# Loading the next tile's input only when its slot is free, and another order of the stages in a hybrid encoder step

## What was changed

The position of the stages and of the fills in ORDER changes (11 fill steps in an iteration, as before). The load of the next tile is tried at the head of an iteration and after each FILL, and is issued once no fill step of the group that holds the slot is queued. If it hasn't been issued when the tile's own norm1 is reached, the queue is drained there and the load is issued.

```diff
-    ORDER = ["F.norm1", "B.init", "B.qk_tr", "FILL1", "F.xnT", "B.scores0", "B.scores1", "FILL1", "F.kvq",
-             "B.hgrn_a", "FILL1", "B.pv0", "B.pv1", "FILL2", "B.hgrn_o", "FILL2", "F.qf", "F.gates1", "B.mixT",
-             "FILL1", "F.gates2", "B.oproj", "FILL2", "F.gates3", "F.vg", "FILL1", "F.gates4", "B.hn2T"]
+    ORDER = ["B.init", "B.qk_tr", "FILL2", "B.scores0", "B.scores1", "FILL2", "B.hgrn_a", "FILL1", "F.norm1",
+             "B.pv0", "B.pv1", "FILL1", "F.xnT", "F.kvq", "B.hgrn_o", "FILL2", "F.qf", "F.gates1", "B.mixT",
+             "FILL1", "F.gates2", "B.oproj", "FILL1", "F.gates3", "F.vg", "FILL1", "F.gates4", "B.hn2T"]
...
-    load_x(tiles[0])
+    def slot_free(tl):
+        g = tl["grp"]
+        if g is None or g < 2:
+            return True
+        return not any(tag[0] <= g - 2 for tag, _ in fillq)
+
+    def try_prefetch(tl):
+        if tl is not None and not tl.get("loaded") and slot_free(tl):
+            load_x(tl)
+            tl["loaded"] = True
+
+    def ensure_loaded(tl):
+        if not tl.get("loaded"):
+            if tl["grp"] is not None and tl["grp"] >= 2:
+                drain_through(tl["grp"] - 2, ("A", "B", "F2", "fin"))
+            load_x(tl)
+            tl["loaded"] = True
+
     for i in range(len(tiles) + 1):
-        if i + 1 < len(tiles):
-            nt_ = tiles[i + 1]
-            if nt_["grp"] is not None and nt_["grp"] >= 2:
-                drain_through(nt_["grp"] - 2, ("A", "B", "F2", "fin"))
-            load_x(nt_)
+        nxt = tiles[i + 1] if i + 1 < len(tiles) else None
+        if i == 0:
+            ensure_loaded(tiles[0])
+        try_prefetch(nxt)
...
         for name in ORDER:
             if name.startswith("FILL"):
                 pop_fill(int(name[4:]))
+                try_prefetch(nxt)
                 continue
+            if name == "F.norm1" and ft is not None:
+                ensure_loaded(ft)
```

## The program it belongs to

```python
for l in range(DEPTH):                      # DEPTH = 1, D_MODEL = 1024, D_FF = 2816
    hn = rmsnorm(h, norm1[l])
    q, logf, k, v, g, aq, ak, av = project(hn, w_in[l], lb, pos_p)   # one projection, 2816 columns
    S_fin, o_blocks = lax.scan(step, S_meta, blocks)       # HGRN2 recurrence, 4 heads of 128x128
    o_att = sink_attention(qb, keys, vals, attn_sinks[l], valid_p)  # window 128, 8 q heads, 2 kv heads
    h = finish_layer(...)

def finish_layer(h, o_hg, g_hg, o_att, ...):
    mixed = jnp.concatenate([hgrn_readout(o_hg, g_hg, hg_norm_l), rmsnorm(o_att, attn_norm_l)], -1) @ w_out_l
    h = h + mixed
    gate, up = jnp.split(rmsnorm(h, norm2_l) @ w_ffn_in_l, 2, axis=-1)
    return h + (jax.nn.silu(gate) * up) @ w_ffn_out_l
y_prompt = rmsnorm(h, final_norm)           # (32, 2048, 1024); x_sample is (8, 32, 1024)
```

## The kernel as it stood

| | us |
|---|---|
| median of 3 runs | 4648.28 |
| lowest run | 4628.84 |
| the profiled execution, its own time | 4629.78 |
| span of its slowest core (core 7) | 4628.7 |
| TensorE (PE) busy | 3501.9 (76%) |
| ScalarE (ACT) busy | 1831.3 (40%) |
| VectorE (DVE) busy | 1514.8 (33%) |
| GpSimd (POOL) busy | 615.6 (13%) |
| mean granted TensorE clock, cores 0 to 7 | 0.891 to 0.893 |

### Profiler output for the unedited kernel

One profiled execution on the slowest core, in us unless ns is written; L12 is line 12 of the kernel. 1 busy time (PEld: TensorE's weight loads), 2 busy tenths in 40 slices (PEclk: granted clock), 3 DMA queues, 4 the chain that ended last, 5 costly groups with the idle time before them and its releaser, 6 DMA issues.

```text
span 4628.7 us, 68213 instructions; the slowest of 8 cores (4617.7 to 4628.7 us)
## 1 busy us (share of the span) xinstructions
PE 3501.9 (76%) x24146; PEld 2087.8 (45%) x24146; DVE 1514.8 (33%) x2991; ACT 1831.3 (40%) x3171; POOL 615.6 (13%) x1104
## 2 busy tenths in 40 slices
PE   0056968778796978778796978879696978879595
PEld 0033454545353454545354454536354454535354
DVE  0033333333333333333333333333333333333321
ACT  0045435353434435353444434343543435343411
POOL 1021111010201111110201111110201111110100
PEclk9977989889897989989798989989798988989796
DMA  9910322313131322313132221313122221313134
GB/s 140 121 33 5 101 83 80 108 51 128 43 103 58 101 87 73 115 46 119 47 99 70 92 96 65 123 37 107 62 94 82 87 101 60 128 33 106 50 123 161
DMA packets 90590, 395.36 MB, mean 85 GB/s; under 512 B 10624, under 2 KB 15456, under 8 KB 80560
## 3 DMA queue, kind: packets, MB, share of 16 engines
q1 hardware_dynamic: 88384, 365.28, 24.5%
q0 software_dynamic: 1872, 25.72, 4.4%
HBM read 380.80 MB, written 53.18 MB: 94 GB/s over the span
## 4 chain that ended last, share of the span: by engine, by line
PE 35%; ACT 21%; issue 14%; DVE 11%; POOL 10%; another core or an unknown queue 4%; DMA 2%; DVEq 1%; ACTq 1%; POOLq 0%; SPq 0%
PE bank L766 14%; PE bank L742 13%; PE bank L433 3%; ACT s_tn L493 3%; POOL s_stat L371 2%; PE bank L426 2%; DVE s_h L708 2%; ACT s_sgt L748 2%; DVE s_bb L501 2%; ACT L598 2%; POOL s_qf L390 2%; ACT s_PTc L611 2%; ACT s_PTp L598 1%; ACT s_PTm L620 1%
## 5 line engine op out<-in xcount | busy, mean ns | idle before, releaser
L742 PE MATMUL bank<-s_hn2T,s_w1r 128*128 128x512 bf16 (+1 forms) x5984 | 1349.5, 381 | 110.9 <-ACT s_sgt L748 55.1
L742 PEld LDWEIGHTS bank<-s_hn2T,s_w1r 128*128 128x128 bf16 x5984 | 574.8, 102 | 802.2 <-issue 228.8
L766 PE MATMUL bank<-s_w2r,s_actT 128*128 128x256 bf16 x5720 | 632.4, 274 | 18.9 <-DVE s_actT L750 13.5
L371 POOL TENSOR_TENSOR s_stat<-s_stat,s_mhalf 128x1 f32<-128x1 f32 (+1 forms) x326 | 209.0, 641 | 3200.6 <-DVE s_stat L369 3200.6
L766 PEld LDWEIGHTS bank<-s_w2r,s_actT 128*128 128x128 bf16 x5720 | 560.9, 98 | 89.1 <-issue 22.0
L750 DVE TENSOR_TENSOR s_actT<-bank,s_sgt 128x512 bf16<-128x512 f32 (+1 forms) x374 | 249.7, 668 | 1008.7 <-PE bank L742 521.8
L378 PE MATMUL bank<-s_ident,s_xn 128*128 128x128 bf16 x1048 | 102.8, 257 | 622.8 <-DVE s_xn L417 493.5
L433 PE MATMUL bank<-s_w_in_sb,s_xnT 128*128 128x512 bf16 (+1 forms) x2096 | 459.8, 378 | 17.0 <-ACT s_PTc L613 13.9
L378 PEld LDWEIGHTS bank<-s_ident,s_xn 128*128 128x128 bf16 x1048 | 81.5, 115 | 663.0 <-issue 652.1
L704 PE MATMUL bank<-s_w_out_sb,s_xnT 128*128 128x512 bf16 x1040 | 308.3, 463 | 52.4 <-DVE s_xnT L381 52.4
L433 PEld LDWEIGHTS bank<-s_w_in_sb,s_xnT 128*128 128x128 bf16 x2096 | 217.6, 105 | 241.5 <-issue 58.9
(11 more groups left out here) (148 smaller groups left out, 3999.5 us busy)
## 6 DMA issues: line engine op xcount, KB each, us to landing
s_w1r<-w1s SPq DMA_DIRECT2D x374, 512.0 KB, 3.7
s_w2r<-w2s SPq DMA_DIRECT2D x68, 1408.0 KB, 7.2
s_h<-xp SPq DMA_DIRECT2D x64, 512.0 KB, 6.1
yp<-s_h SPq DMA_DIRECT2D x64, 512.0 KB, 4.5
w1s<-w POOLq DMA_DIRECT2D x22, 512.0 KB, 104.9
s_w_in_sb<-w_in POOLq DMA_DIRECT2D x1, 5632.0 KB, 40.7
w2s<-w POOLq DMA_DIRECT2D x4, 1408.0 KB, 185.1
s_w_out_sb<-w_out POOLq DMA_DIRECT2D x1, 2048.0 KB, 52.4
```

The lines of the kernel that those rows point to most:

```text
L371: C.op("pool", lambda: P.tensor_tensor(out=rsx, in0=msx, in1=mhalf[:, 0:n], op=ALU.pow), r=[b_msx, b_mhalf], w=[b_rsx])
L742: C.op("pe", lambda bk=bk, kc=kc, cc=cc: T.matmul(bk[:, 0:N], lhsT=w1r[:, slot, kc, cc:cc + 128], rhs=hn2T[:, hsl, kc, c0:c0 + N], start=( ...
L766: C.op("pe", lambda fc=fc: T.matmul(bkF[:, 0:256], lhsT=actT[:, fc, st * 128:(st + 1) * 128], rhs=w2r[:, slot, fc, :], start=(fc == 0), st ...
```

## A guess before measuring

TensorE was taken as nearly full in two iterations of a period, the other two as bound by their dependent chains; 125 + 50 + 72 = 247 instead of 263 us, 16 us less in each of 15 drains: 4375 us, range 4230 to 4530.

## Timing with the edit

Slower: a run takes 0.92% more time than it did.

The kernel became slower by about 0.9%: the ratio to the kernel before is 1.0092, with a 95% interval of 1.0072 to 1.0112. The profiled execution spans 4671.6 us on its slowest core, where before it was 4628.7 us. In some executions of every kernel one die or both run at a lower granted clock and take longer; the ratios and spans here are of the other executions, and of the kernel after these took 4672.6 to 4675.9 us. The forecast was 4375 us.

What follows compares the result with a forecast made beforehand.

Steps and rivals of the forecast that it cites:

- The deferred load: Third and fourth iterations of a period: 11 down-projection steps in one, 5 in the other, 50 and 72 us, 16 us less per drain.
- norms with load: Fourth iteration, after its last down-projection step: final norms 8 us, input load 6.1 us and some queueing, 17 us, now exposed.
- the unfilled rest: Fourth iteration, after the input load: norm1 and everything behind it, without fills, about 35 us.
- the part up to the last down-projection step: Start of the fourth iteration, until the last of its 5 down-projection steps: 20 us.
- the first two iterations "125 us as now": The two iterations with all 22 gate/up fill steps, TensorE nearly full: together 125 us, as before the change.
- The freed attention output: Keys and queries projected after it, so no wait for the rope on the shared buffer: worth a little where nothing fills.
- The other side: Exposed norm and load stall ACT and DVE, PSUM banks stay unread in first two iterations: 17 us lost per period, about 4890 us.

Runs made afterwards that it cites:

- run 919: Not a run label: 919 ns is the mean time of rope instruction L388 on GpSimd, for 671, in the kernel after with the query rope behind the power.

## Looking back

### Why the prediction was wrong

**The deferred load: right in mechanism and nearly in size.** The forecast was 50 us for the third iteration of a period and 72 for the fourth, with the final norms and the input load exposed. Measured are 50.1 and 67.8 us. Of the fourth's three parts, norms with load came to 17.6 us for 17 and the unfilled rest to 35.5 for 35; the part up to the last down-projection step took 14.7 us for 20. With the deferred load alone and the old order of stages, the kernel took 4429 us, 0.956 of before; a period fell from 263.0 to 249.3 us.

**The step that failed: the first two iterations "125 us as now".** The forecast took the new order of stages to be neutral where TensorE is already full. By the marks used for the measurement, these two iterations took 129.6 us before and 148.2 us after, 18.6 us more, against 15.5 us gained in the other two. This sets the result. The forecast's only ground was that TensorE is nearly full there. That fullness was a balance in which each silu emptied its PSUM bank just in time: TensorE's waits for it were 1.1 us at most, and one in each iteration grew to 3.8 to 5.1 us.

**The main cause: the rope of the next tile stands in GpSimd's queue ahead of the power for the recurrence norm, directly ahead of a double gate/up fill.** (The rope is the rotary step on the projected queries; the power turns the mean square of the recurrence output into the factor of its norm.) The new order has the projection of keys and queries immediately before the recurrence output. At one such stop the power's operand was ready at 2086.09 us, but the rope had to end first, and the power began at 2089.33. VectorE, ScalarE and the silu behind them wait in order, TensorE stops for 5.11 us where it stopped for 1.04 before, and the next eight matmuls run at half clock, 3.57 us for 1.89. Three runs bear it out:
- moving only the projection in the kernel before to that place gave the same stop (4.84 us) and 11.4 us more in the two full iterations, 4775 us in all for 4627 (a single execution);
- exchanging only projection and recurrence output in the kernel after took the wait for the silu in two iterations from 10.9 to 2.6 us and the time to 4337 us, 0.936 of before;
- sending only the five rope instructions behind the power, TensorE's order untouched, took the time from 1.009 to 0.981 of before. So GpSimd's queue alone has a part of 0.028, in times of the kernel before, of the 0.053 by which the new order is slower than the old one with the same deferred load. How the rest of what the exchange gave divides is not shown. In that last run the rope lengthened VectorE's part of the chain by 1.4 us; with the exchange the readout starts 4.8 us ahead of the fill, and less is lost to the clock. These were not separated.

**A part of the loss has other sources.** With the exchange made, the two full iterations still take 133.0 us for 129.6, with waits for the transposed norm (5.4 us) and behind the scores (3.0 us), which were 1.4 and 0.7 us in the kernel before. Splitting the double fill at the scores left the two full iterations as long as they were. No run moved the first norm by itself, so its share is not known.

**The freed attention output: a small gain, as forecast, and lost again elsewhere.** The forecast named as a small gain where nothing fills that the attention output no longer waits for the rope on their shared buffer. Early in the run, from about 317 us, three iterations have no fills. With only the projection moved they took 42.8 to 43.2 us for 43.6 to 43.8, so this gain is there. The recurrence norm now waits for the same rope there, on the same queue. In the whole new order these iterations took 44.3 to 45.2 us; as the rope stood ahead of the power in both kernels, this comes from the other moves of the order and was not traced. With projection and recurrence output exchanged they took 39.7 to 40.1 us.

**The other side was half named.** The strongest counter-case of the forecast was that the exposed norm and load stall ScalarE and VectorE and that the packed front half leaves PSUM banks unread in the first two iterations, 17 us lost per period *instead of* gained. Banks were left unread there, for 18.6 us, but not through the exposed norm and load, as with both exposed in the old order the two iterations took 129.7 us for 129.6. GpSimd, where the chain was held up, isn't in the counter-case. And the loss came beside the gain and not in its place, so the two nearly cancel: the outcome lies within 2%, to which the forecast gave 0.10, and the agreement of 17 with 18.6 us is luck. The order of every queue around the fills had changed, and none of them had been followed through.

The Trainium skill, page "TensorE: Matmul & The Clock Gate", Part 1, section "What's actually happening", says that the array's default is the lower level and that activity releases it. The traces agree: granted clock 0.50 in the 10 us from 2270 us of the kernel after, in which TensorE was busy for 0.98 us, and 0.98 in the two full iterations of before.

### What to carry to other kernels

Where an engine is nearly full, the order of its neighbours' queues is still worth several per cent: before moving a stage, write down for each helper engine what then stands ahead of the instruction that the next PSUM release depends on. Separate a scheduling change into its parts: deferring the load alone was worth 4.4%, and one pair of neighbours in the new order, the wrong way round, ate all of it. With the pair exchanged the new order is even the better one, 4337 us for the 4429 us of the deferred load alone. Price a stop of TensorE with what the clock takes afterwards, here 5.1 us plus 1.7 us on the next eight matmuls.

### What the runs showed of the hardware that was not expected

Two VectorE instructions with both inputs in SBUF became slower when they ran beside GpSimd's rope. The first fence has the instruction groups of VectorE in the kernel after, the second in the kernel with the rope behind the power (count, then busy us and mean ns of one, then the engine's idle time just before them):

```profile
L682 DVE TENSOR_TENSOR s_S<-s_lf,s_ebL 128x512 f32<-128x512 f32 x66 | 45.9, 695 | 6.9
L671 DVE TENSOR_TENSOR s_mixed<-s_osq,s_stat 128x512 bf16<-128x512 f32 x65 | 45.0, 692 | 221.9 <-POOL s_stat L371 221.9
```

```profile
L684 DVE TENSOR_TENSOR s_S<-s_lf,s_ebL 128x512 f32<-128x512 f32 x66 | 106.1, 1607 | 6.9
L673 DVE TENSOR_TENSOR s_mixed<-s_osq,s_stat 128x512 bf16<-128x512 f32 x65 | 69.4, 1068 | 44.9 <-POOL s_stat L371 44.9
```

The same work takes 1607 ns for 695 and 1068 for 692, while the state instruction between them, which reads one input from PSUM, stays at 0.68 us. Two of the rope's five instructions on GpSimd became slower as well, in the mean of the run 919 ns for 671 (L388) and 973 for 722 (L392). The Trainium skill, page "SBUF — State Buffer", section "SBUF: two separate sides", says that a VectorE operation with two SBUF inputs and a GpSimd operation that reads SBUF exclude one another. The two lengthened instructions and the unchanged one agree with that. So an order that moves GpSimd's work behind the critical instruction can lose part of the gain again on VectorE.
